# A hybrid decoder layer on eight cores: first loads of two stages issued earlier, and two small products of a unit placed together

### What is the reference?

```python
def rwkv7_time_mix(p, prev, wkv0, lw):
    ...
    log_w = -jax.nn.softplus(-(lw['w0'] + jnp.tanh(xw) @ lw['w2'])) - 0.5   # "decay"
    decay = jnp.exp(-jnp.exp(log_w))
    a = jax.nn.sigmoid(lw['a0'] + xa @ lw['a2'])                            # "key rate"
    ...
    def step(S, inp):
        r_t, w_t, k_t, v_t, kk_t, a_t = inp
        sa = jnp.einsum('bhij,bhj->bhi', S, -kk_t)
        S = (S * w_t[:, :, None, :] + sa[..., None] * (kk_t * a_t)[:, :, None, :]
             + v_t[..., None] * k_t[:, :, None, :])
        return S, jnp.einsum('bhij,bhj->bhi', S, r_t)

def hybrid_mixer(h, pos, kv_bufs, shift_prev, wkv_prev, lw):
    ...
    merged = jax.nn.sigmoid(gate_a) * y_a + jax.nn.sigmoid(gate_b) * y_b
    out = (merged @ lw['w_out']).astype(h.dtype)
```

### Which lines change?

In B, the three 1 MB loads `Vc` of the sample group's values go out at blocks 23, 27 and 40 instead of all at block 40; SP issues D's first loads inside B's last turns, POOL its four small ones at its end of B, and the wait for the attention rows' stores moves to later points. In D, SP issues E1's first two loads at t = 37; the waits for the RWKV output's stores move to E1, ahead of the loads that read them. In the unit, `rhs_rows(c, 1)` comes first, then `dec` and `al` back to back, which use rows 0 to 63 and 64 to 127 of PE and different banks. Two pads shift E1's buffers.

```diff
+                if t in (NB + 7, NB + 11, 2 * NB + 8):
+                    j = {NB + 7: 1, NB + 11: 2, 2 * NB + 8: 0}[t]
+                    if j == 0:
+                        s.wait_ge(*BV.to("sprod", 11))
+                    s.dma_start(out=Vc[j][:],
...
                 if t == 2 * NB + 8:
-                    for j in range(3):
...
+                if t == NQ + 3:
+                    s.wait_ge(*BP.to("proj", NQ - 1, 2))
+                    s.wait_ge(*BP.to("S", NQ - 1, 0))
+                    s.wait_ge(*BP.to("S", NQ - 1, 1))
+                    s.wait_ge(d_spill, 16)
+                    D_first_loads(s)
...
                 s.wait_ge(d_kv[i], 16 * stores_before(NQ, i))
-                s.wait_ge(d_oa[i], 16 * NB // 2)
...
             p.wait_ge(d_bmask, 16)
+            p.wait_ge(*BP.to("proj", NQ - 1, 2))
+            D_first_casts(p)
...
+        def D_first_casts(p):
             for dst, src in ((bonesb[:], bones_d), (eye2, i64x2_d), (maskG[:], maskG_d), (maskL[:], maskL_d)):
                 p.dma_start(out=dst, in_=src).then_inc(d_dcp, 16)
+
+        def D_first_loads(s):
+            s.dma_start(out=hc[0][:], in_=hT_d[:, :, 0:512]).then_inc(d_hc[0], 16)
+            for dst, src in ((mu_c[:], mu_c_d), (cols8[:], cols8_d), (w2a2[:], w2a2_d), (bo2[:], bo2_d)):
+                s.dma_start(out=dst, in_=src).then_inc(d_dc, 16)
+            for dst, src in ((cen[:], cen_d), (gnc[:], gnc_d), (g2a[:], g2_d[0:128, :]), (g2b[:], g2_d[128:160, :])):
+                s.dma_start(out=dst, in_=src).then_inc(d_dc2, 16)
...
+                if t == NU + LAG_C:
+                    s.wait_ge(*DV.to("A", NU - 1))
+                    s.wait_ge(*DG.to("KT", NU - 1))
+                    s.wait_ge(*DP.to("gate", 27))
+                    s.wait_ge(*DV.to("Mst", NU - 1))
+                    for i in range(2):
+                        s.wait_ge(d_oa[i], 16 * NB // 2)
+                    s.dma_start(out=hc1[0][:], in_=hT_d[:, :, 0:512]).then_inc(d_in[0][0], 16)
+                    s.dma_start(out=qc1[0][:], in_=qT_d[:, :, 0:512]).then_inc(d_in[0][1], 16)
...
-            s.wait_ge(d_ob[0], 16 * 16)
-            s.wait_ge(d_ob[1], 16 * 16)
             s.wait_ge(d_wkvp, 32)
...
+                if isC:
+                    rhs_rows(c, 1)
+
                 if isE:
...
+                    pe.wait_ge(*DV.to("mix", e, 8 + a_))
                     mm(pb[E1][:, :], w2a2[0:64, ac], lw[0:64, :]).then_inc(*DP.by("dec", e))
-                if isC:
-                    rhs_rows(c, 1)
+                    mm(pb[E0][:, :], w2a2[64:128, ac], lw[64:128, :]).then_inc(*DP.by("al", e))
                 if isP:
                     pe.wait_ge(*DV.to("G2", p))
                     pe.wait_ge(*DV.to("L0", p))
                     step(p, 1)
-                if isE:
-                    pe.wait_ge(*DV.to("mix", e, 8 + a_))
-                    mm(pb[E0][:, :], w2a2[64:128, ac], lw[64:128, :]).then_inc(*DP.by("al", e))
...
+                    if e == 0:
+                        for i in range(2):
+                            v.wait_ge(d_oa[i], 16 * NB // 2)
...
+                    if ch == 0 and j < 2:
+                        continue
...
+                    if j == 2 and ch < 2:
+                        for i in range(2):
+                            s.wait_ge(d_ob[i], 16 * (10 + 6 * ch))
```

More of the change, by code:

```diff
@@ L432, in B_sync @@
                     s.dma_start(out=num_d[g - 1, tok0:tok0 + d * 127 + 1:d, :], in_=nr[b % 3][:, 0, :]).then_inc(d_nr[b % 3], 16)
-                if t == 2 * NB + 8:
-                    for j in range(3):
[L435 to L438, removed]
+                if t in (NB + 7, NB + 11, 2 * NB + 8):
[3 more added lines that the diff above has]
+                    s.dma_start(out=Vc[j][:],
+                                in_=ck_d[j][:, 0:GROUPS[j][0]:GROUPS[j][1], 512:1024].rearrange("b m c -> m b c")).then_inc(d_vc, 16)
+                if t == 2 * NB + 8:
                     s.wait_ge(d_sq, 48)
@@ L997, in build, with D_pool @@
         order = list(first_tile)
-        def D_pool(p):
+        def D_first_casts(p):
             for dst, src in ((bonesb[:], bones_d), (eye2, i64x2_d), (maskG[:], maskG_d), (maskL[:], maskL_d)):
                 p.dma_start(out=dst, in_=src).then_inc(d_dcp, 16)
+        def D_first_loads(s):
[4 more added lines that the diff above has]
+                s.dma_start(out=dst, in_=src).then_inc(d_dc2, 16)
+        def D_pool(p):
             p.memset(carry[:], 0.0).then_inc(*DG.by("carry0"))
@@ L1695, in build @@
         with ExitStack() as ph:
-            pad1 = sb(ph, "pad1", [128, 512], BF16)
+            pad1 = sb(ph, "pad1", [128, 336], BF16)
             Wg = sb(ph, "Wg", [128, 8, 2048], BF16)
             hc1 = [sb(ph, f"hc1{i}", [128, 8, 512], BF16) for i in range(2)]
+            pad2 = sb(ph, "pad2", [128, 192], BF16)
             qc1 = [sb(ph, f"qc1{i}", [128, 4, 512], BF16) for i in range(2)]
```

### What did one profiled run look like?

One profiled execution on the slowest core, in us unless ns is written; L12 is line 12 of the kernel. 1 busy time (PEld: TensorE's weight loads), 2 busy tenths in 40 slices (PEclk: granted clock), 3 DMA queues, 4 the chain that ended last, 5 costly groups with the idle time before them and its releaser, 6 DMA issues.

```text
span 2595.1 us, 60319 instructions; the slowest of 8 cores (2552.4 to 2595.1 us)
## 1 busy us (share of the span) xinstructions
PE 2129.3 (82%) x22666; PEld 1185.3 (46%) x22857; DVE 1336.7 (52%) x2300; ACT 1036.3 (40%) x2349; POOL 450.0 (17%) x599
## 2 busy tenths in 40 slices
PE   2899998676367887878888888766999789999998
PEld 1455554233135555545555555532454334444443
DVE  3575656676255766666676667442345431211233
ACT  5465665454134555536455554310212331111111
POOL 0343223233121111221111111110011001111000
PEclk9999999788677889878888888656999999999999
DMA  9825207752200001260101000425143745454232
GB/s 214 196 92 134 65 35 139 46 97 51 64 22 6 28 4 32 31 55 12 31 11 32 6 18 15 64 44 121 42 103 70 214 115 58 53 62 50 61 113 83
DMA packets 152586, 174.45 MB, mean 67 GB/s; under 512 B 74812, under 2 KB 120268, under 8 KB 151272
## 3 DMA queue, kind: packets, MB, share of 16 engines
q1 hardware_dynamic: 65600, 119.68, 17.7%
q0 software_dynamic: 86704, 50.91, 15.7%
HBM read 162.93 MB, written 50.91 MB: 82 GB/s over the span
## 4 chain that ended last, share of the span: by engine, by line
PE 60%; DVE 13%; issue 10%; ACT 8%; DMA 6%; POOL 1%; DVEq 0%; SPq 0%; another core or an unknown queue 0%; ACTq 0%; POOLq 0%
PE ps L1107 23%; PE ps L2089 12%; PE ps L1956 8%; PE ps L2128 6%; PE ps L478 4%; DMA oaT_scr<-t_oaT 3%; DVE t_nr L751 2%; ACT t_Pq L640 1%; DVE t_G L1507 1%; POOL t_kb L708 1%; DMA t_Axst<-x 1%; PE ps L2028 1%; DVE t_NW L1670 1%; ACT t_Lt L1503 1%; PE ps L1286 1%
## 5 line engine op out<-in xcount | busy, mean ns | idle before, releaser
L1107 PE MATMUL ps<-t_hc,t_Wr 128*128 128x512 bf16 (+1 forms) x806 | 204.3, 399 | 56.4 <-DMA t_bo<-bo 28.2
L478 PE MATMUL ps<-t_W,t_hT 128*128 128x512 bf16 x736 | 182.8, 397 | 16.1 <-ACT t_Vr L676 7.3
L2105 DVE TENSOR_TENSOR t_actT<-t_sgl,ps 128x512 bf16<-128x512 f32 (+1 forms) x110 | 62.1, 581 | 254.5 <-PE ps L2089 254.2
L2089 PE MATMUL ps<-t_hF,t_WU 128*128 128x512 bf16 (+1 forms) x880 | 174.2, 337 | 0.0
L2089 PE MATMUL ps<-t_hF,t_WG 128*128 128x512 bf16 (+1 forms) x847 | 171.8, 337 | 2.9 <-ACTq L165 0.9
L1107 PE MATMUL ps<-t_NW,t_Lt 64*64 64x128 bf16 (+1 forms) x2560 | 113.0, 241 | 69.0 <-DVE t_NW L1670 36.1
L640 ACT ACTIVATE t_Pq<-ps,t_nm 128x256 bf16<-128x256 f32 (+1 forms) x384 | 158.5, 441 | 24.6 <-DVE t_mx L759 13.4
L2128 PE MATMUL ps<-t_Wd,t_actT 128*128 128x512 bf16 (+1 forms) x733 | 160.7, 379 | 1.8 <-DVEq L165 1.1
L2098 ACT ACTIVATE t_sgl<-ps 128x512 f32<-128x512 f32 (+1 forms) x110 | 56.3, 512 | 253.8 <-PE ps L2089 253.8
L649 ACT COPY t_Pk<-ps 128x1024 bf16<-128x1024 bf16 (+1 forms) x96 | 82.3, 858 | 183.9 <-PE ps L527 171.9
L1407 ACT ACTIVATE t_tmix<-ps,t_mu_c 128x512 f32<-128x512 f32 (+1 forms) x108 | 74.2, 687 | 191.5 <-PE ps L1107 130.7
(11 more groups left out here) (357 smaller groups left out, 4522.2 us busy)
## 6 DMA issues: line engine op xcount, KB each, us to landing
t_hc<-hT_scr SPq DMA_DIRECT2D x12, 1024.0 KB, 9.1
kv_p<-t_kv SPq DMA_DIRECT2D x21, 512.0 KB, 2.7
num_scr<-t_nr SPq DMA_DIRECT2D x32, 264.0 KB, 2.9
t_nr<-num_scr SPq DMA_DIRECT2D x16, 528.0 KB
t_Axst<-x SPq DMA_DIRECT2D x16, 512.0 KB, 11.8
t_Rxst<-x SPq DMA_DIRECT2D x16, 512.0 KB, 4.7
x_scr<-t_Rxst SPq DMA_DIRECT2D x16, 512.0 KB, 2.9
t_Yxst<-x_scr SPq DMA_DIRECT2D x16, 512.0 KB, 4.2
```

The lines of the kernel that those rows point to most:

```text
L478: ins = pe.matmul(pb[M1_ if j == 1 else M0_], lhsT=hT[:, kc, tok0:tok0 + d * 127 + 1:d], rhs=W3[k % 2][j][:, kc, :], start=(kc == 0), stop ...
L1107: return pe.matmul(out, lhsT=lhsT, rhs=rhs, start=start, stop=stop, skip_group_check=True)
L2089: ins = pe.matmul(pb[2 * (i % 2) + j][:, 0:n_], lhsT=W[f % 2][:, kc, :], rhs=hF[:, kc, hc0:hc0 + n_], start=(kc == 0), stop=(kc == 7), ski ...
L2105: v.tensor_tensor(out=actT[:, i // 5, oc0:oc0 + n_], in0=sgl[i % 2][:, 0:n_], in1=pb[2 * (i % 2) + 1][:, 0:n_], op=ALU.mult).then_inc(*FV. ...
```

### How fast was the old version?

| what | value |
|---|---|
| time, 3 runs | median 2624.52 us (2621.24 to 2762.47) |
| profiled execution: its own time / span of the slowest core | 2596.64 us / 2595.1 us (core 6) |
| busy share PE / PEld / DVE / ACT / POOL | 82% / 46% / 52% / 40% / 17% |
| chain that ended last, by engine | PE 60%, DVE 13%, issue 10%, ACT 8%, DMA 6% |
| stage B to D, idle time of PE | 28.2 us |
| stage D to E1, idle time of PE | 18.4 us |
| D, 780 to 1700 us: granted clock of PE | 0.80 to 0.85 of full speed |

### Faster or slower?

Change in run time: -0.62%.

The changed kernel takes 2611.2 us (median of 20 runs, 2585.43 to 2738.44) beside 2623.56 us before (20 runs, 2606.12 to 2810.72). The ratio is 0.9938, 95% interval 0.9909 to 0.9967: about 16 us faster, where 40 us were forecast. Each kernel also has slower executions, and the ratio compares the fast ones alone, so it is not the quotient of the two medians. The profiled execution took 2599.45 us, its span is 2597.6 us on core 4.

The account below looks back on a forecast made before the run. The prediction took serial waits as the bound: DMAs at two stage ends, a PE-ACT-DVE chain inside RWKV units. Terms 21 + 16 + 5 - 2 = 40 us less gave 2584 us, range 2560 to 2608.

Parts of the forecast that it names:

- End of attention: Between attention and the RWKV stage: early loads and the unawaited last store take about 21 of 26.6 us away.
- the landing time of the first loads: End of attention: loads issued about 5 us before the last store land near 678 us, instead of 698.84 us.
- End of the RWKV stage: Before the merge: 4.04 us of store and 12.87 us of load leave the path; 16 us go.
- the price of the third load: End of the RWKV stage: the third load, still issued late, gives about 1 us back.
- Values loaded in three parts: In attention: spreading the 1 MB value loads removes traffic that slowed a store, a mostly overlapped wait; 5 us less.
- The unit: RWKV units: key rate's product leaves its place behind step 1, decay starts later; the stage gets about 2 us longer.
- The later start of the decay: RWKV unit: decay starts behind the rows product, which waits for the state, some 1.5 us later.
- 1.4 us more each: Six RWKV units where ACT loads its table before the decay: each gets about 1.4 us longer.
- between 0.7 us less and 0.3 us more: RWKV units without a table load before the decay: expected change per unit.
- The strongest way to the other side: RWKV units: products run serially and all 32 units lose 1.4 us on ACT, 45 us against loads' 42: 2628 us.

### Why the forecast had the right sign and less than half came

The change makes the kernel 16 us faster (ratio 0.9938, 0.9909 to 0.9967); 40 us less were forecast, a time of 2584 us in a range of 2560 to 2608 us, and 2611.2 us came. The main cause of the shortfall is that loads begun earlier were not finished as much earlier: at the end of attention they run while stores in pieces of 256 bytes are in flight, and then the largest constant load takes a mean of 19.1 us instead of 8.7. This place fell 13.5 us short, and the end of the RWKV stage another 11.

**End of attention: 21 us forecast, 7.5 us measured.** The step that failed: the forecast took the landing time of the first loads, about 7 us, from a moment at which the last store had already landed, and put it where stores were in flight. It read the store's 16.45 us on the chain as a wait that goes when nobody waits; it was also a sign of what loads behind it would meet. With the loads issued early, the 512 KB load landed after a mean of 19.1 us (8.7 before the change), and the idle time of PE fell only from 29.3 to 21.8 us (means of 8 cores). With the layout of these stores alone changed to pieces of 1 KB, a store landed in a median of 1.9 us instead of at least 16.4, the load in a mean of 6.0 us, the idle time was 7.2 us, and the kernel took 0.9799 of the time before (0.9744 to 0.9855). The idle time is then 22.1 us shorter than before the change, the forecast's gain at this place (most of the rest came inside attention, which went from 596.5 to 565.5 us), and it shows the cause: the layout of the stores in small pieces. The Trainium skill's page "DMA: Bandwidth & Descriptors", section Specifications, gives 512 B as the least transfer for line rate, with a read-modify-write below it. The landing times here agree in direction: at least 16.4 us in pieces of 256 B, 1.9 us in pieces of 1 KB, for the same 128 KB. That a read-modify-write is the reason no run here shows.

**Who ends the stage.** That POOL would hold the stage's end was not foreseen. Its four small loads moved into attention, and its drain at the stage's end lasted until they had landed (last landing at 689.7 us, stage end at 690.34 us). On the profiled core the chain shows POOL for 24.96 us there. But SP, held at the issue of its own loads, came to the stage's end only 2.0 to 6.5 us ahead of POOL (8 cores, about 4 us in the mean), so POOL's wait accounts for some 4 us of the shortfall at most.

**End of the RWKV stage: 16 us forecast, about 5 us measured.** The idle time ahead of the merge did fall, from 17.0 to 5.1 us, but the merge got 6.8 us longer. The failed step is the price of the third load, put at 1 us. It is issued only at the stage's start and takes 12.97 us on the profiled core, as long as the load that had been on the path before (12.87 us); PE has some 6 us of products ahead of it, and waited for it 5.5 us in the mean of 8 cores, where it had waited 0.3 us. The forecast had the row with that duration and did not use it. On two of 8 cores there was a second cost: POOL's drain waited for its weight loads, which now run beside the two early loads, and the idle time was 12.3 and 10.6 us instead of 3. With the early loads and the old order in the unit no core had this, so these runs do not separate the two early loads from other delays.

**Values loaded in three parts: 5 us forecast.** Attention took 593.8 and 598.9 us in the two profiled executions without the early loads and 596.5, 590.0 and 589.1 us in the three with them: 4.5 us less in the mean, with a spread as large. The term may be right; it is not shown.

**The unit: 2 us longer forecast, 6 to 9 us in the profile, 6 us and unsettled in time.** The later start of the decay was read rightly, the gain elsewhere was not. The two products run side by side (1.13 us for both), so in every turn of the pipeline (some 30 us) the key rate's product is gone from PE's order; the decay starts 1.3 to 1.5 us later, and ACT, which evaluates it first, passes that on. In the six turns in which ACT loads its table ahead of the decay 1.4 us more each was forecast, and the turn went from 31.30 to 32.95 us. For the others "between 0.7 us less and 0.3 us more" was said, and the sum of 2 us needs some 6 us gained there. With the order alone changed they stayed the same within 0.1 us (29.24 and 29.21 us, and 29.41 and 29.47 us with the early loads). ACT reaches the key rate no sooner (11.22 us into the turn, 10.88 before), which points to ACT's order and not PE's saved product as the limit; no run tested that by itself. Stage D took 1061.2 and 1064.1 us with the old order, 1073.3 and 1067.3 with the new one. In time, the new order alone gave 1.0023 (0.9971 to 1.0075), and the early loads without it 0.9915 (0.9874 to 0.9956); the difference has the sign that the turns show, but neither comparison settles it. The page "TensorEngine Tiling (Array Packing)" of the Trainium skill, section Key Properties, says that different tiles can run in parallel; the 1.13 us, beside 1.12 us for one product alone, agree.

**The strongest way to the other side** was that the two products run one after the other and every unit loses 1.4 us. They do not, and only the six turns with a table load lost it.

**The sum by stages:** 7.5 + 11.9 - 6.8 + 4.5 from the loads, 17 us, less some 6 to 9 us from the unit's order, gives 8 to 11 us; the timed 16 us have an interval of 9 to 24. The single profiled executions of the two kernels cannot settle more: in them the five stretches add up to 2 us longer, because attention was 2.7 and the RWKV stage 12.1 us longer.

### What carries over to other kernels?

Moving a load ahead of a stage's end saves only what its landing time allows at the new place: take that time from a row in which the same DMAs are in flight, and look at what is queued ahead of it. A store that lands late with hardly any bytes moving is a cost to mend first: making its pieces 1 KB gave some 36 us on top of the 16 us of the whole change. Count the last load that a stage still needs, not the first, and see which engine acts first on the result of a moved product before crediting PE's saving. Loads issued early also stand ahead of what the same engine has to issue next: here they delayed the last store by 12.7 us.

### What did the runs show of the hardware?

- A 128 KB store in pieces of 256 B landed after a median of at least 16.4 us, in pieces of 1 KB after 1.9 us, and a 512 KB load issued among the former took a mean of 19.1 us instead of 6.0 us.
- POOL's drain at a stage's end lasted until the loads that POOL had issued were in: 24.96 us on the chain with slow loads, 7.97 us with quick ones, and on each of 8 cores it ended 0.6 us after the last of them landed.
- SP was held 9.62 us at the issue of one 512 KB load while such stores were in flight, 0.6 to 1.4 us in the kernel with pieces of 1 KB.
- Two f32 products of 64 rows each, on the lower and the upper half of PE's rows and into different banks, took 1.13 us together, as long as one alone (1.12 us at the same clock).
